# Row loads moved forward in the first group, and sample rows of the values on four column groups

## The edit

- Quarter 2 of the input gets a buffer of its own together with the turned weights (`pt_and_x`), the bias-table row moves into the bias tile, SP no longer waits for the low part of quarter 2 ahead of row blocks 0 to 3, and it issues the later blocks in the order 4, 6, 5, 8, 7. ACT's first attention step no longer waits for the store of the table.
- The schedule of A is written anew: squares come earlier, the sums of the odd blocks are steps of their own (`SR`), the turning of the norms and the scaling of A come one K step earlier, and part of the small DVE work (`LV`) later.
- For C, D and B tile 8 of the values is no longer 24 fp32r matmuls. `sample_parts` does eight fp32 matmuls with the last 32 rows of `xown` as weights, feature block k on column group k % 4; the result is four partial sums in four strips of the bank. ACT copies it to `vpart`, and a new step `VS` adds the strips with one fp32 matmul by a picker and is then read out as tile 8 was. For C and D it comes first among the values, and for B last as before. The ring tile of these weights is now also held until this step has been computed.
- In A's attention the chain of the second head of a pair comes one tick later, and `G` and `F` of D come one and one K step later.

```diff
@@ schedule
-            out.append((t, 1, ("X", g, y)))
+            out.append((t + (y - u if g == "A" else 0), 1, ("X", g, y)))
...
-            out += v_out(4) + [("XS", 3, 0), ("XS", 3, 1)] + v_out(5) + [k[0][2], ("SQ", 0), ("SQ", 1)]
-            out += v_out(6) + [("SQ", 2), ("SQ", 3)] + v_out(7, 8) + [("SQ", 4), k[0][3], ("SQ", 5), ("W", "k", g, 1), q[0], ("SQ", 6), q[1], ("SQ", 7)]
-            out += [k[1][0], ("SQ", 8), ("R",), ("W", "v", nxt, 0), k[1][1], ("W", "v", nxt, 1), ("RT",), k[1][2], ("AS", 0), k[1][3], ("AS", 1)]
+            out += v_out(4) + [("XS", 3, 0), ("XS", 3, 1)] + v_out(5) + [k[0][2], ("SQ", 0), ("SQ", 2), ("SQ", 1)]
+            out += [v[6], ("SR", 1), ("E", 6), ("SQ", 3), v[7], ("SR", 3), ("E", 7), ("SQ", 4), ("SQ", 5), v[8], ("E", 8), ("SQ", 6), ("SQ", 7)]
+            out += [k[0][3], ("W", "k", g, 1), ("SQ", 8), q[0], ("SR", 5), q[1], ("SR", 7), ("R",), k[1][0], ("W", "v", nxt, 0), ("RT",), ("AS", 0)]
+            out += [k[1][1], ("AS", 1), ("W", "v", nxt, 1), k[1][2], ("LV",), k[1][3]]
             return out
-        elif g != "B":
-            v = v[:2] + [("W", "k", g, 0)] + v[2:]
-        out = v + ([("G",)] if g == "D" else []) + k[0][:1]
-        out += [("F",)] if g == "D" else []
-        out += k[0][1:]
+        if g == "B":
+            return v + k[0] + [("VS", g)] + q
+        v = v[-1:] + v[:1] + [("VS", g), v[1], ("W", "k", g, 0)] + v[2:-1]
+        out = v + k[0][:1]
+        out += [("G",), k[0][1], ("F",)] + k[0][2:] if g == "D" else k[0][1:]
@@ tile_used
+                if name == "w_v" and at > 1:
+                    eng.wait_ge(p_full, PROJ["V", GROUPS[at // 2], 8] + 1)
@@ buffers
-            flat = [KT[1]..., V[1]..., work[:, :, :].rearrange("p a n -> p (a n)")[:, 0:KD * CH]]
+            pt_and_x = sb("weights_turned", [P, KD * CH])
+            flat = [KT[1]..., V[1]..., pt_and_x]
...
-            brow = PT[0:8, 0, 0:BAND]
+            brow = bias[0:8, :, :].rearrange("p h c -> p (h c)")[:, BAND:2 * BAND]
@@ pool_steps
+                    elif step == last_key("A"):
+                        new_keys("A", 1)
+                        store_keys("A")
@@ values_out
+                    if t == 8 and step != sample_values(g):
+                        w = slice(P if g == "B" else 0, 2 * P + (4 if g == "D" else 0))
+                        nc.scalar.copy(vpart[:, w], bank(step)[:, w]).then_inc(read_sem(step), 1)
+                        return
@@ attend, ACT
-                        if u == 0:
-                            act.wait_ge(tab_out, 16)
@@ pe_steps
+                def sample_parts(step):
+                    g, out = step[1], bank(step)
+                    bank_free(step)
+                    pe.wait_ge(x_own, 1)
+                    pe.wait_ge(wf_in, 16)
+                    at = P if g == "B" else 0
+                    for k in range(KD):
+                        t = TILES.index(("w_v", 2 * GROUPS.index(g) + k // 4, True))
+                        pe.wait_ge(w_in[t % RING], 16 * (t // RING + 1))
+                        rows, x = slice(32 * (k % 4), 32 * (k % 4) + 32), xown[:, k, OWN - 32:]
+                        first = k % 4 * 2 * P
+                        last = nc.tensor.matmul(out[rows, at:2 * P], x, ring[:, t % RING, first + at:first + 2 * P], start=k < 4, stop=k >= 4, skip_group_check=True)
+                        if g == "D":
+                            last = nc.tensor.matmul(out[rows, 2 * P:2 * P + 4], x, wf[:, k, :], start=False, stop=k >= 4, skip_group_check=True)
+                    last.then_inc(p_full, 1)
+                def sum_sample_parts(step):
+                    g = step[1]
+                    bank_free(step)
+                    pe.wait_ge(rounded, 1)
+                    evacuated(pe, ("V", g, 8))
+                    w = slice(P if g == "B" else 0, 2 * P + (4 if g == "D" else 0))
+                    nc.tensor.matmul(bank(step)[0:DEC_S, w], vpick[:, :], vpart[:, w], start=True, stop=True).then_inc(p_full, 1)
@@ sync
-                            sp.wait_ge(x_lo, KD * 3)
                             for t in range(4):
                                 x_rows(t)
...
-                            for t in range(4, SLOTS + 1):
+                            for t in (4, 6, 5, 8, 7):
                                 x_rows(t)
```

More of the change, by code:

```diff
@@ L117, in value_tiles, with sample_values, last_values @@
     return (6, 7, 8) if g == "B" else range(9)
+def sample_values(g):
+    return ("V", g, 8) if g == "A" else ("VS", g)
+def last_values(g):
+    return ("V", g, 8 if g in "AB" else 7)
 def key_blocks(g):
@@ L234, in encoder @@
         SCHED = schedule()
-        PROJ = numbered(s for s in SCHED if s[0] in ("V", "K", "Q", "TAB", "F", "FT", "O", "PLE", "HALF", "HN"))
+        PROJ = numbered(s for s in SCHED if s[0] in ("V", "VS", "K", "Q", "TAB", "F", "FT", "O", "PLE", "HALF", "HN"))
         SPLITS = numbered(s for s in SCHED if s[0] == "W")
@@ L348, in encoder @@
             rstd = sb("x_rstd", [P, TOK], until=early)
+            vpart, vpick = sb("sample_values_in_four_parts", [P, 2 * P + 4], until=early), sb("sample_row_picker", [P, DEC_S], until=early)
             xsum, rcol = sb("x_squares_sums", [P, 9], until=early), sb("x_rstd_columns", [P, 9], until=early)
@@ L542, in store_values @@
                     x, at = BUF[g], (P if g == "B" else 0)
[L543 removed]
+                    evacuated(pool, sample_values(g))
+                    evacuated(pool, last_values(g))
                     if g == "A":
@@ L617, in pool_steps @@
                             table_store()
+                    elif step == last_key("A"):
+                        new_keys("A", 1)
+                        store_keys("A")
                     elif kind == "AS":
-                        new_keys("A", step[1])
+                        if step[1] == 0:
+                            new_keys("A", 0)
                         if step[1] == 1:
-                            store_keys("A")
                             store_values("A")
@@ L626, in pool_steps @@
                             store_keys(step[1])
-                    elif kind == "V" and step[2] == 8 and step[1] != "A":
+                    elif kind == "V" and step[1] in "CD" and step == last_values(step[1]) or kind == "VS" and step[1] == "B":
                         store_values(step[1])
@@ L699, in values_out @@
                 def values_out(step):
-                    _, g, t = step
+                    g, t = step[1], 8 if step[0] == "VS" else step[2]
                     projected(act, step)
+                    if t == 8 and step != sample_values(g):
+                        w = slice(P if g == "B" else 0, 2 * P + (4 if g == "D" else 0))
+                        nc.scalar.copy(vpart[:, w], bank(step)[:, w]).then_inc(read_sem(step), 1)
+                        return
                     if g in PREV2:
@@ L849, in scale_first_keys @@
                 def scale_first_keys(j):
-                    evacuated(dve, ("K", "A", j, 3 if j == 0 else 1))
-                    n = TOK if j == 0 else 2 * CH
+                    evacuated(dve, ("K", "A", j, 3 if j == 0 else 0))
+                    n = TOK if j == 0 else CH
                     k = KT[BUF["A"]][:, j, 0:n]
@@ L869, in rounded_constants @@
                     nc.vector.tensor_copy(picker_s[:, :].rearrange("p (h r) -> p h r", h=4), pick[0:65, :].unsqueeze(2).broadcast_to((65, 4, 32)))
+                    nc.vector.tensor_reduce(vpick[:, :], ident.rearrange("p (j c) -> p c j", j=4)[:, DEC_S:, :], AX.X, ALU.add)
                     nc.vector.tensor_copy(ident_r[:, :], ident).then_inc(rounded, 1)
@@ L891, in keys_out @@
                         dve.wait_ge(kv_out[BUF[g]], STORED[PREV2[g]])
-                    if g == "A" and (j == 0 or n < 2):
+                    if g == "A" and (j == 0 or n == 0):
                         nc.vector.tensor_copy(KT[BUF[g]][:, j, lo:hi], bank(step)[:, 0:hi - lo]).then_inc(read_sem(step), 1)
@@ L1040, in dve_steps @@
                         rstd_columns()
+                    elif kind == "SR":
+                        sum_squares(step[1])
+                    elif kind == "LV":
                         lam_value()
-                    elif kind == "SQ" and step[1] % 2:
-                        sum_squares(step[1])
                     elif kind == "TAB":
@@ L1353, in pe_steps @@
                             first_values(step[2])
+                    elif kind == "V" and step[2] == 8 and step[1] != "A":
+                        sample_parts(step)
                     elif kind == "V":
                         values(step)
+                    elif kind == "VS":
+                        sum_sample_parts(step)
                     elif kind == "K":
```

11 lines of the change are left out of this document (6 added, 5 removed).

## The program it belongs to

```python
xn = _rmsnorm(h, g_attn)
aq, ak, av, bq, bk, bv, cq, ck, cv, dq, dk, dv, df = split(xn @ w_in)
...
o = concatenate([a_out, b_out, c_out, d_out])
h = h + o @ w_out
h = h + square(relu(rmsnorm(h, g_mlp) @ w_up)) @ w_down
h = h + sigmoid(h @ w_ple_gate) * (p_l @ w_ple_proj)
```

## Baseline

| | |
|---|---|
| median of 3 runs | 430.35 us (430.17 to 430.62) |
| the profiled execution | 430.29 us |
| its span on the slowest core, core 4 | 428.5 us |
| spans of the other cores | 421.0 to 427.9 us |
| PE busy | 411.9 us (96%) |
| DVE, ACT, POOL busy | 165.4, 128.9, 52.5 us |

### One profiled run, no edit

How to read it: one execution, slowest core, us unless ns; L and a number is a source line. 1 busy time by engine, 2 the same in 40 slices (tenths; PEclk the granted TensorE clock), 3 DMA queues, 4 the chain that set the end, 5 groups by cost and what they waited for, 6 DMA issues and landing times.

```text
span 428.5 us, 8196 instructions; the slowest of 8 cores (421.0 to 428.5 us)
## 1 busy us (share of the span) xinstructions
PE 411.9 (96%) x3425; PEld 388.6 (91%) x3425; DVE 165.4 (39%) x352; ACT 128.9 (30%) x281; POOL 52.5 (12%) x75
## 2 busy tenths in 40 slices
PE   9899959999999999999999999999999999999992
PEld 8899959898999889889997879999999999999991
DVE  2655356290945276666324435531111100000135
ACT  2755326454532044415124344231111100000022
POOL 0001280320014200110084000000000000000032
PEclk9999969999999999999999999999999999999997
DMA  6947979460004410000440189778887847787501
GB/s 163 277 164 197 308 169 238 165 217 2 15 2 148 161 35 17 14 3 24 175 128 8 58 264 382 245 260 282 261 278 257 275 164 234 278 306 256 198 2 56
DMA packets 25941, 71.61 MB, mean 167 GB/s; under 512 B 3664, under 2 KB 9912, under 8 KB 25904
## 3 DMA queue, kind: packets, MB, share of 16 engines
q1 hardware_dynamic: 22544, 64.57, 46.3%
q0 software_dynamic: 2976, 6.22, 5.3%
q10 hardware_dynamic: 384, 0.29, 0.2%
HBM read 69.43 MB, written 3.32 MB: 170 GB/s over the span
## 4 chain that ended last, share of the span: by engine, by line
PE 85%; DMA 7%; DVE 4%; ACT 2%; POOL 1%; issue 1%; SPq 0%; DVEq 0%; ACTq 0%
PE scores L1645 33%; PE projected L1108 11%; PE projected L1110 10%; PE projected L1109 10%; DMA work<-x_rows 4%; PE scores L1257 4%; PE turned L1285 3%; DMA keys_turned<-x_turned 3%; PE projected L1165 3%; PE projected L1303 2%; PE projected L1339 2%; PE scores L1666 2%; PE projected L1327 1%; POOL work L525 1%; PE projected L1314 1%; DVE w_keys_lo L884 1%
## 5 line engine op out<-in xcount | busy, mean ns | idle before, releaser
L1108 PE MATMUL projected<-w_values_hi,x_hi 128*128 128x256 f32 (+5 forms) x240 | 68.2, 286 | 1.9 <-DVE x_lo L824 1.2
L1109 PE MATMUL projected<-w_values_lo,x_hi 128*128 128x256 f32 (+5 forms) x240 | 66.5, 278 | 0.0
L1110 PE MATMUL projected<-w_values_hi,x_lo 128*128 128x256 f32 (+5 forms) x240 | 66.5, 278 | 0.0
L1645 PE MATMUL scores<-h_times_gain,weight_ring 128*128 128x144 f32 x512 | 63.0, 286 | 0.0
L1645 PE MATMUL scores<-hidden,weight_ring 128*128 128x144 f32 x512 | 62.9, 286 | 0.0
L1645 PEld LDWEIGHTS scores<-h_times_gain,weight_ring 128*128 128x128 f32 x512 | 62.9, 190 | 0.0
L1645 PEld LDWEIGHTS scores<-hidden,weight_ring 128*128 128x128 f32 x512 | 62.8, 190 | 0.0
L1108 PE MATMUL projected<-x_hi,w_keys_hi 128*128 128x260 f32 x192 | 56.7, 295 | 4.6 <-DVE queries_turned L901 4.6
L1109 PE MATMUL projected<-x_lo,w_keys_hi 128*128 128x260 f32 x192 | 55.3, 288 | 0.0
L1110 PE MATMUL projected<-x_hi,w_keys_lo 128*128 128x260 f32 x192 | 55.3, 288 | 0.0
L1108 PEld LDWEIGHTS projected<-w_values_hi,x_hi 128*128 128x128 f32 (+1 forms) x240 | 42.2, 176 | 5.6 <-issue 2.4
(11 more groups left out here) (248 smaller groups left out, 582.2 us busy)
## 6 DMA issues: line engine op xcount, KB each, us to landing
weight_ring<-w_up SPq DMA_DIRECT2D x32, 512.0 KB, 4.8
weight_ring<-w_down SPq DMA_DIRECT2D x32, 512.0 KB, 5.1
weight_ring<-w_v SPq DMA_DIRECT2D x8, 512.0 KB, 4.5
work<-x_rows SPq DMA_DIRECT2D x8, 512.0 KB, 8.9
weight_ring<-w_q SPq DMA_DIRECT2D x8, 512.0 KB, 6.9
weight_ring<-w_out SPq DMA_DIRECT2D x8, 512.0 KB, 10.5
weight_ring<-w_ple_gate SPq DMA_DIRECT2D x8, 512.0 KB, 5.7
weight_ring<-w_k SPq DMA_DIRECT2D x6, 512.0 KB, 11.1
```

The source lines that it names most:

```text
L1108: nc.tensor.matmul(out, ah, bh, start=first, stop=False)
L1109: nc.tensor.matmul(out, ah, bl, start=False, stop=False)
L1110: return nc.tensor.matmul(out, al, bh, start=False, stop=last)
L1645: last = nc.tensor.matmul(product_bank(step), w[:, (k % KD) * P:(k % KD) * P + P], operand[:, k, :], start=k == 0, stop=k == blocks - 1)
```

## Expected

PE, busy 96% of the span, was taken as the bound, with a stall from late row blocks. On core 4, 428.5 - 6.8 - 0.7 = 421.0, slowest 421.1; with 1.8 between span and time, 422.9 us (range 421.0 to 426.8).

## Timing with the edit

The edit saved 1.5% of the run time.

The changed kernel takes 424.36 us in the median beside 430.45 of the kernel before on the same chip: ratio 0.9854, interval 0.9834 to 0.9873. The change makes the kernel 1.5% faster; 422.9 us was predicted. The profiled execution took 423.99 us with a span of 422.2. A second set of executions on another chip gave 0.9856 (0.9832 to 0.9880).

What follows compares the result with a forecast made beforehand.

Steps and rivals of the forecast that it cites:

- The stall and the clock: PE behind A's queries: 4.57 us stall and 2.46 us slow clock go, about 0.2 us stays; -6.8 us.
- The chain of row blocks: SP issues blocks 0 to 3 without the wait; block 7 lands at 52, turning columns ready at 57.9.
- Rival 1: Row blocks still late: PE waits at the turning of the norms, 425 to 427.4 us; chance 0.14.
- Rival 4: Masks late for A's first scores, now about 70; alone costs up to 2 us, 424.9; chance 0.05.
- The port: DVE's low part beside POOL's square takes 2.73 us; by the exclusive-lock rule the stall is 0.7, not 0.2 us.
- The strips: Sample tiles of C and D: fp32 records overlap 2.9 at a time, 1.2 us in C; VS and form change 0.55.
- The new waits in C and D: VS takes a bank and ACT reads out its operand: PE waits +0.4 us in C and +0.4 in D.
- The step that failed: B: B's sample tile: shorter tile buys nothing, the next step waits for DVE; only VS adds, +0.3 us.
- Part 2: Sample rows in C, D and B: -1.0 - 0.8 + 0.3 + 0.4 + 0.4 = -0.7 us.
- the slowest core: Core 4 ends at 421.0 us, other cores within some tenths, so 421.1 for the slowest.

Runs made afterwards that it cites:

- part 1 alone: Changed kernel with the sample rows of the values computed as before; schedule, buffers and row order of A stay changed: 423.09 us, ratio 0.9856.
- second run with the wait back: Changed kernel with SP again waiting for the low part of quarter 2 before row blocks 0 to 3, on another chip: 436.07 beside 438.68 us before.

## Looking back

### Why the prediction was nearly right

**The stall and the clock: right.** Forecast -7.03 + 0.2. Between the queries' first matmul and A's first scores part 1 alone took 27.88 to 21.00 us on core 4, -6.9; the stall was 0 there, the window behind it at 1.00.

**The chain of row blocks: right in its order and nearly in its times.** SP was to be done with block 7 at 47.1 (47.3), the block to land at 52 (52.3), the low part to be made from 51.7 (51.78), the last sum done at 57.2 (56.0), the columns there at 57.9. They came at 56.8, since the low part was done by 53.0 and not by 54.5. Rival 1 had its chance from the landing of block 7, and the 5 us taken for it were right (5.4). The first four blocks took 12.6 to 14.8, longer than the 11.9 that the prediction names as the largest; that did no harm, as ACT and POOL came to them without a wait at 37.37 and 37.89. Rival 4 didn't come: the last mask was issued at 56.52 and took 9.9 us, so it was there at 66.4 for scores at 69.24.

**The port: the lock held on both cores, and the prediction read its price the wrong way for core 4.** On core 3 the low part started 0.04 us behind POOL's square and took 2.93, and the queries waited 0.5, the columns 0.3: the sum that the prediction gives for the rule of the lock. On core 4 DVE was first, by 0.5 us: its low part took 1.23, and it was POOL's square that grew to 2.48. The prediction's own times have the low part start at 51.7 and the square at 52, so DVE ahead; yet it gave the low part 2.73 us, which is what a low part takes that came second, and by the rule it would have held it up still longer. The small stall (0.2 forecast, 0 measured) thus came out near for another reason than the one given. A difference of half a microsecond in a landing decides between the two cases.

**The strips: right.** C 1.2 forecast, 1.01 measured; D 1.55, 1.14. `VS` was put at 0.55; its rows in C show 0.60, and the matmuls behind it start 0.83 later than they would without it. By that difference the change of form costs some 0.2 there, and some 0.1 at the strips. That agrees with the Trainium skill, page "TensorEngine Tiling (Array Packing)", section "Key Properties" (a change of mode drains the engine), at these few tenths.

**The new waits in C and D: too high.** Forecast +0.4 and +0.4 on top of the present 0.6. Measured 0.35 and 0.18 in place of it; with part 1 alone, which has the later tick as well, the 0.6 is gone too. The sum of C and D came to -1.6 instead of -1.0.

**The step that failed: B.** "B: ... Only `VS` comes on top: +0.3." The tile bought nothing, as said, but the cost was 1.4: `VS` 0.42 and 0.99 for a wait that the prediction does not list. It works out who takes the banks in C and D, and not in B. The first output in B's stage, `("O", "D", 0)`, takes the bank that `VS` left, two steps on; ACT reads it out behind two exponentials of D, here at 231.94, and PE stands 0.87 us. Part 2 became -0.2 in mean span, and nothing in the time, in place of -0.7: C and D gave 0.6 more than forecast, B cost 1.1 more.

**The term that was mis-sized: the slowest core.** "Other cores ... end within some tenths of the same, so 421.1 for the slowest": +0.1. Core 4 came to 420.4 (421.0 forecast), but core 3 to 422.2, 1.8 more; in the second set the slowest core lies 1.4 above the mean. Taking away the big stall brought the cores together (the slowest lay 3.2 above the mean in the kernel before) but left the small waits that differ by core: for the low part of the first quarters of x (0 to 1.9 us, on other cores each time), for the queries and the columns. In the profiled execution the slowest span is 1.1 over the forecast and so is the time, 423.99; the other 0.4 of the 1.5 us lie between this execution and the median of 424.36.

That core 4 itself lies so near is luck in part: B cost 1.1 us more than forecast, C and D gave 0.6 more (in the mean of the cores) and the stall 0.2, and about 0.9 us of what core 4 gained beyond that no run assigns.

### What to carry to other kernels

A step that uses a ping-pong bank delays the step two places on by its own read-out: for each inserted step ask who takes its bank next and what the reading engine has ahead of the read-out. Ask it in every group where the step stands, above all where it seems free. Shortening a tile in front of a wait that hangs on another engine's work gives nothing. A sum made on one core predicts that core; the time is that of the slowest of eight, whose small waits fall differently each time, and here it lies 1 to 2 us above the mean.

### What was not expected of the hardware

- POOL's square and DVE's low part exclude each other to the end of the instruction, whichever started first. On eleven cores of three profiles DVE's low part, begun 0.04 to 1.47 us behind the start of POOL's square, ended 1.07 to 1.09 us after that square's end and took 1.50 to 2.93; where it began first it took 1.23, and POOL's square took 2.48 instead of 1.89 (core 4 of the changed kernel). DVE's sum, which reads one operand and not two, is not held up: in the earlier trace rows it ran to 56.31 beside POOL's square from 55.99, and the two took 1.22 and 1.89; on core 2 of the second run with the wait back it started at 55.41, inside a square from 55.21, and they took 1.20 and 1.89. The lock of the first two is what the Trainium skill, page "SBUF — State Buffer", section "SBUF: two separate sides", says of that pair of ports.
- Sixteen fp32 records of 256 columns on four strips of 32 columns take 1.01 us, on one strip 3.57: 3.5 at a time. The gate's 16 records of four columns add 0.13 between them, and some 0.5 when on one strip.
- A wait of 2.92 us was followed by 5.36 us at a granted clock of 0.70, on a chip that granted less than 1.00 elsewhere too; one of 4.57 us by 0.50. The waits of 0.87 and 1.13 us in B left it at 1.00.
